# A hybrid SSM, attention and mixture-of-experts layer: fixed places for expert rows, and another order of TensorE's work in the projection chunks

**Profiler page.** How to read it: one execution, slowest core, us unless ns; L and a number is a source line. 1 busy time by engine, 2 the same in 40 slices (tenths; PEclk the granted TensorE clock), 3 DMA queues, 4 the chain that set the end, 5 groups by cost and what they waited for, 6 DMA issues and landing times.

```text
span 1747.4 us, 23011 instructions
## 1 busy us (share of the span) xinstructions
PE 1497.4 (86%) x8676; PEld 960.7 (55%) x8676; DVE 532.8 (30%) x1000; ACT 160.3 (9%) x321; POOL 242.8 (14%) x373
## 2 busy tenths in 40 slices
PE   5999999999998689879879779789778789787773
PEld 3677777777777565545545445445445445444341
DVE  6899998873101521001001001001000010110107
ACT  3011111114000200000000000000000000000001
POOL 3666666600000210000000000000000000000003
PEclk9999999999999589999989999999999899999996
DMA  6554545433594268999999999999999999999973
GB/s 176 136 146 109 148 112 142 114 106 105 184 302 149 68 227 316 417 411 397 419 408 395 418 408 403 411 408 413 393 408 417 396 406 415 410 409 414 403 281 135
DMA packets 202834, 521.34 MB, mean 298 GB/s; under 512 B 23184, under 2 KB 171760, under 8 KB 175280
## 3 DMA queue, kind: packets, MB, share of 16 engines
q1 hardware_dynamic: 187552, 487.79, 73.7%
q10 hardware_dynamic: 13120, 17.90, 3.3%
q0 software_dynamic: 2128, 15.21, 3.0%
HBM read 498.91 MB, written 21.95 MB: 298 GB/s over the span
## 4 chain that ended last, share of the span: by engine, by line
DMA 46%; PE 33%; DVE 10%; issue 4%; SPq 4%; POOL 1%; ACT 0%; DVEq 0%; ACTq 0%; POOLq 0%
DMA e_ring<-in_w_exp_up_dram 43%; PE bank L975 13%; PE bank L1264 8%; SPq L580 3%; PE bank L1195 2%; DMA e_ring<-in_w_exp_down_dram 2%; PE bank L1125 2%; DVE e_ring L1467 2%; SPq L552 1%; PE bank L1283 1%; PE bank L1017 1%; PE bank L1248 1%; PE bank L1009 1%; DVE e_ring L1471 1%; PE bank L986 1%
## 5 line engine op out<-in xcount | busy, mean ns | idle before, releaser
L1264 PE MATMUL bank<-e_ring,xT_exp 128*64 128x256 f32 x4096 | 496.9, 403 | 144.7 <-DMA e_ring<-in_w_exp_gate_dram 110.8
L1264 PEld LDWEIGHTS bank<-e_ring,xT_exp 128*64 128x64 f32 x4096 | 305.0, 145 | 347.4 <-DMA e_ring<-in_w_exp_gate_dram 133.7
L975 PE MATMUL bank<-xT,w_ring 128*128 128x288 f32 x1024 | 258.0, 411 | 0.7 <-issue 0.7
L1283 PE MATMUL bank<-e_ring,hidT 128*64 128x512 f32 x1024 | 228.0, 596 | 17.8 <-DVE hidT L1746 16.6
L975 PEld LDWEIGHTS bank<-xT,w_ring 128*128 128x128 f32 x1024 | 193.1, 191 | 56.9 <-issue 5.1
L975 PE MATMUL bank<-hT,w_ring 128*128 128x288 f32 x896 | 221.6, 408 | 0.0
L1741 DVE TENSOR_TENSOR hid<-bank,sig_exp 128x256 f32<-128x256 f32 x32 | 13.6, 424 | 627.7 <-ACT sig_exp L926 627.7
L975 PEld LDWEIGHTS bank<-hT,w_ring 128*128 128x128 f32 x896 | 170.1, 191 | 46.1
L720 POOL DMA_INDIRECT e_ring<-expert_rows_out,idx x6 | 5.5, 925 | 1075.5 <-ACT all_stored_mark L749 1074.0
L1283 PEld LDWEIGHTS bank<-e_ring,hidT 128*64 128x64 f32 x1024 | 69.6, 137 | 154.1 <-issue 118.4
L1752 DVE COPY rows<-bank 128x512 f32<-128x512 f32 x32 | 22.1, 692 | 221.7 <-PE bank L1283 221.7
(11 more groups left out here) (298 smaller groups left out, 1138.6 us busy)
## 6 DMA issues: line engine op xcount, KB each, us to landing
e_ring<-in_w_exp_gate_dram SPq DMA_DIRECT2D x64, 2048.0 KB, 24.1
e_ring<-in_w_exp_up_dram SPq DMA_DIRECT2D x64, 2048.0 KB, 25.6
e_ring<-in_w_exp_down_dram SPq DMA_DIRECT2D x64, 2048.0 KB, 26.0
w_ring<-in_w_in_dram SPq DMA_DIRECT2D x32, 1024.0 KB, 6.1
w_ring<-in_w_out_dram SPq DMA_DIRECT2D x16, 1024.0 KB, 7.0
w_ring<-in_w_ple_gate_dram SPq DMA_DIRECT2D x16, 1024.0 KB, 24.7
expert_rows_out<-hT POOLq DMA_DIRECT2D x3, 1536.0 KB, 9.5
w_ring<-in_ssm_w_glu_dram SPq DMA_DIRECT2D x4, 1024.0 KB, 5.0
```

The costliest lines, as they stand in the source:

```text
L975: last_mm = pe.matmul(out, weights(k), moving[:, k, :], start=(k == 0), stop=(k == n - 1))
L1264: mm = pe.matmul(gu[h * B:(h + 1) * B, s % 2, :], xT_exp[:, c, s // 2, :], w[:, c, h * FH:(h + 1) * FH], start=(s == 0 and c == 0), stop=( ...
L1283: mm = pe.matmul(bank[h * B:(h + 1) * B, 3 + n, :], hidT[:, c, half, :], e_ring[:, 2 * (NGU + half) + c, h * DH2 + n * 512:h * DH2 + (n + ...
```

**Timings so far.**

| what | value |
|---|---|
| time, median of 3 (lowest to highest) | 1749.11 us (1746.69 to 1752.3) |
| time of the profiled execution | 1749.11 us |
| its span in the profile | 1747.4 us |
| TensorE busy | 1497.4 us (86%) |
| VectorE busy | 532.8 us (30%) |
| GpSimd busy | 242.8 us (14%) |
| 200 to 440 us: TensorE, VectorE, GpSimd busy | 235.22, 186.49, 86.99 us |
| 200 to 440 us: share of the DMA engines, GB/s | 0.44, 119 |
| 700 to 1200 us: share of the DMA engines, GB/s | 1.02, 408 |

**Computes.**

```python
proj = x @ lw['w_in']                      # 2048 -> 4096 columns: q, k, v, u, 8 heads of 128
attn = stick_breaking(q, k_all, v_all, ...)
bu = einsum(u, b_bar); h = associative_scan(a, bu); y = einsum(h, c).real + d_skip * u
out = gelu(y) * sigmoid(gelu(y) @ w_glu + b_glu)
h = layer_norm(ALPHA * x + merged @ lw['w_out'])
moe = hier_moe(h, ...)                     # top 2 of 32 experts for each token
def expert_block(xi, e):
    hid = silu(xi @ w_gate[e]) * (xi @ w_up[e])
    return hid @ w_down[e]
x_new = layer_norm(ALPHA * h + moe + ple)
```

**Change tried.** There are three parts.

1. Each expert gets 64 rows of its own in the tensor of results (`ys_dram`), at row 64 * e, where rows were packed one expert after the other before. The store's row is no longer read from a table, VectorE computes the places with the same number of operations, and the tensor grows from 1216 to 2624 rows.
2. GpSimd issues a further DMA of zeros for each chunk (`clear_rest`, 48 rows of each of 4 experts, 1.5 MB), for the rows that a short store may leave unwritten; the zeros for further blocks move from the loop to ahead of it. ScalarE waits for all of them (`PAD_STORES`) behind the last chunk, as it waited for the fewer ones before.
3. In a chunk of TensorE `y_out(c, 0)` moves from behind the fourth projection to directly behind `bu(c, 2)`, and `bu(c, 3)` from behind the fourth projection to the chunk's end, behind the attention's last products.

```diff
-    YROWS = 2 * T + B + NOV * B
+    YROWS = (NE + NOV) * B
...
-    ys_more = ys_dram[XROWS:YROWS, :].rearrange("(b r) n -> r b n", r=B)
+    ys_more = ys_dram[NE * B:YROWS, :].rearrange("(b r) n -> r b n", r=B)
+    ys_rest = ys_dram[0:NE * B, :].rearrange("(b r) n -> r b n", r=B)[B // 4:B]
...
-        PAD_STORES = 16 * (2 + NOV // 3)
+        PAD_STORES = 16 * (1 + NOV // 3 + NCH)
...
+            def clear_rest(c):
+                n = NE // NCH
+                pool.dma_start(ys_rest[:, ds(c * n, n), :], zeros_x[B // 4:B, :].unsqueeze(1).to_broadcast([B - B // 4, n, D])).then_inc(pad_stored, 16)
...
                 table(pool, own, c, cb, tp1, tp2).then_inc(table_ready, 1)
+                clear_rest(c)
...
             pool.dma_start(xs_dram[2 * T:XROWS, :], zeros_x).then_inc(pad_stored, 16)
-            pool.dma_start(ys_dram[2 * T:XROWS, :], zeros_x).then_inc(pad_stored, 16)
+            for i in range(0, NOV, 3):
+                pool.dma_start(ys_more[:, i:i + 3, :], zeros_x.unsqueeze(1).to_broadcast([B, 3, D])).then_inc(pad_stored, 16)
+            clear_rest(0)
+            clear_rest(1)
...
                 chunk(i * 2, 0, False)
-                pool.dma_start(ys_more[:, ds(i * 3 - 3, 3), :], zeros_x.unsqueeze(1).to_broadcast([B, 3, D])).then_inc(pad_stored, 16)
                 chunk(i * 2 + 1, 1, False)
...
             def y_store(b, further):
-                row = b * B + (XROWS - NE * B) if further else act.value_load(tab[0:1, ds(b, 1)], min_val=0, max_val=2 * T)
-
...
-                        act.dma_start(ys_dram[ds(row, n), h * DH2:(h + 1) * DH2], y_exp[h * B:h * B + n, :]).then_inc(ye_stored, 16)
+                        act.dma_start(ys_dram[ds(b * B, n), h * DH2:(h + 1) * DH2], y_exp[h * B:h * B + n, :]).then_inc(ye_stored, 16)
...
                 if cur:
                     bu(c, 2, False)
+                    if prev:
+                        pe.wait_ge(y_read, c)
+                    y_out(c, 0)
                 if prev:
                     pe.wait_ge(wgt_ready, c)
...
                 if cur:
                     proj(c, 3, not prev)
-                    bu(c, 3, False)
-                    if prev:
-                        pe.wait_ge(y_read, c)
-                    y_out(c, 0)
...
+                if cur:
+                    bu(c, 3, False)
...
-            own(dve.tensor_scalar(jump, jump, float(XROWS - B), None, ALU.add))
-            own.wait()
-            own(dve.scalar_tensor_tensor(out=picked, in0=rank, scalar=float(B), in1=over_tiles(jump), op0=ALU.is_ge, op1=ALU.mult))
-            own.wait()
-            own(dve.tensor_tensor(place, place, picked, ALU.add))
+            own(dve.scalar_tensor_tensor(out=place, in0=rank, scalar=float(B), in1=over_tiles(jump), op0=ALU.is_ge, op1=ALU.mult))
+            own.wait()
+            own(dve.tensor_tensor(place, place, over_tiles(io[:]), ALU.add))
+            own.wait()
+            own(dve.scalar_tensor_tensor(out=place, in0=place, scalar=float(B), in1=rank, op0=ALU.mult, op1=ALU.add))
```

More of the change, by code:

```diff
@@ L88, in build @@
     NOV = T * 2 // B
-    assert NOV == 3 * (8 // 2 - 1)
+    assert NOV % 3 == 0
     XROWS = 2 * T + B
-    YROWS = 2 * T + B + NOV * B
+    YROWS = (NE + NOV) * B
     RW = NGRP + NE
@@ L1668, in _ @@
             own.wait()
-            own(dve.scalar_tensor_tensor(out=jump, in0=more_at, scalar=float(B), in1=first_row, op0=ALU.mult, op1=ALU.subtract))
+            own(dve.scalar_tensor_tensor(out=jump, in0=more_at, scalar=float(NE - 1), in1=io[:], op0=ALU.add, op1=ALU.subtract))
             own(dve.tensor_tensor(place, rank, over_tiles(first_row), ALU.add))
```

**Outcome.** New time over old: 1.0349, so slower.

The changed kernel takes 1809.82 us (1808.34 to 1812.04) against 1748.47 us: ratio 1.0349, 95% interval 1.0334 to 1.0365, or 61 us slower. The profiled execution took 1813.9 us, the longest of its kernel, so differences read from the profile are some 3 us larger.

A forecast was written before the change was run, and what follows sets the result against it. TensorE was taken to set the pace in the chunks, the expert stage to be bound by its weights. Sum: 1749 + 41 + 4 + 18 = 1812 us; predicted 1811 us, range 1786 to 1826.

The forecast's parts named there:

- The main cause: In the chunks, TensorE waits 7.8 us at the moved `y_out(c, 0)`, less 0.90 us saved: 6.9 us, six times, 41 us.
- The step on the zeros: Zeros of 1.5 MB a chunk, on DMA engines under half busy, were to leave the path as it is.
- the clock: Behind each of six chunk waits, idle TensorE loses granted clock: 3 us a chunk, 18 us.
- the late `bu(c, 3)`: At the chunk's end it should cost nothing, because the next projection hides the scan of tile 3.
- the first chunk: An allowance of 4 us for the first chunk, beside the 41 us for six others.
- the fixed places of the expert rows: In the expert stage, the fixed store row and new places leave the path as it is; weights stay the bound.

**Why the prediction was right in its main part, and which steps of it were off.**

The prediction was 1811 us, the time 1809.82 us. The main cause of the loss is the one it named: the early `y_out(c, 0)`. TensorE's new order as the only change made the kernel 57 us slower, of the 61 us in all. The step on the zeros failed, the clock was put a little too high, and the late `bu(c, 3)` did not do what was said of it; these errors nearly cancelled.

**The main cause: `y_out(c, 0)` stands where its input is not ready.** The prediction read from the kernel before that TensorE would reach it 7.8 us before VectorE ends tile 1, and that the fourth projection, which had covered this time, would come behind the wait. In the changed kernel the waits were 7.6 to 7.95 us in chunks 2 to 6. With TensorE's new order as the only change the kernel took 1805.94 us against 1748.89, 57 us of loss; with the order put back in the changed kernel it took 1765.9 us. With only `bu(c, 3)` moved to the chunk's end it took 1744.49 us. So it is the early `y_out` that costs. It was not moved alone; its part is what the new order loses beyond the late `bu(c, 3)`, and the profile has the waits ahead of it.

**Why tile 1 is late.** GpSimd makes the next chunk's table of rotations at that time, and VectorE is slow beside it: four scans took 4.05 us, and 1.62 us a few microseconds later, when GpSimd had ended. Chunk 1 of the changed kernel shows the same thing without a table: GpSimd was held up there until its inputs came, the scans of tile 1 took 1.62 us, the tile was done at 113.17 us and `y_out` at 114.98 us had no wait. The Trainium skill, "SBUF — State Buffer", section "SBUF: two separate sides", says that VectorE with two inputs in SBUF and a GpSimd operation that reads SBUF share a pair of ports that one of them holds for a whole instruction while the other is blocked. The durations of 4.05 and 1.62 us agree with it, and so does VectorE's operation with one input in PSUM (line 1466), which took 0.74 us beside GpSimd and 0.76 us without it; which part of the 4.05 us was blocked the records do not show.

**The idle TensorE loses its clock: right, and a little smaller than said.** The prediction put 3 us on each of six chunks, 18 us, from one place of the kernel before where the granted clock of 10 us was 0.65, that is 7 us at the lower clock. In the changed kernel the clock fell to 0.50 (1.2 GHz) in the waits of chunks 2 to 6 and stayed there for 3 to 8 us of the work behind them, 5 us in the mean. With TensorE's new order alone a chunk took 53.6 us; with products put into the wait, so that TensorE stood still there for under 0.5 us, the clock stayed at 1.00 (2.4 GHz) and a chunk took 51.1 us. So the term is 2.5 us for a chunk, 15 us for six, and 1.6 us in the first chunk, to which the prediction gave none (from its early `y_out` to its second one 19.8 us against 18.2). The time of the kernel fell only from 1805.94 to 1796.91 us, as the last chunk has no wait and paid 7.5 us for the products put there.

**The step that failed: that the zeros leave the path as it is.** The prediction held 1.5 MB a chunk against DMA engines that were under half busy. But the change also puts a burst at one point: one store of 0.5 MB and five of 1.5 MB, 8 MB, issued by GpSimd within 4 us. The share of the DMA engines at that moment is what counts, not the average:

```profile
82.00:112.00 30.00, 30.00 (x132) 21.53 (x131) 23.02 (x51) 5.85 (x13) 0.00 (x0) 1.00 1.00 208
```

This is the changed kernel from 82 to 112 us (busy times of PE, PEld, DVE, ACT and POOL, granted clock, share of the DMA engines, GB/s): the DMA engines are full. The 1 MB of weights for the last projection of chunk 1 was under way from 82.92 us on, as the chain of waits shows:

```profile
82.92 38.29 DMA w_ring<-in_w_in_dram
```

The burst also held up SyncE, which issues the loads. Its timeline has the first small load for the next table, then the one that GpSimd waited for:

```profile
83.87 32.16 SPq L516 DMA_DIRECT2D e_ring<-in_ssm_b_re_dram  x1
...
119.52 0.45 SPq L517 DMA_DIRECT2D e_ring<-in_ssm_c_im_dram  x1
```

To issue the first took 32.16 us (40.36 us with the same burst and TensorE's order put back), against 3.17 us in the kernel before and 1.00 us with the zeros spread, so the other was issued only at 119.52 us. It landed some 3 us later: GpSimd's 48.8 us were not the time of a slow load but of a late one.

With TensorE's order put back and the same burst the load of weights took 47.3 us, TensorE waited 13.4 us for it, the table of chunk 2 came late for another 4.0 us, and the kernel lost 17 us. With TensorE's order put back and the same bytes spread over the chunks the kernel took 1747.83 us against 1750.7, so the burst is the whole of it. The Trainium skill, "DMA: Bandwidth & Descriptors", section "Queues, rings and completion order", says that each DMA engine serves the queues that have work in turns. A load that takes 38 to 47 us instead of 6.2 beside a full queue of stores agrees with it, as it would with other ways of sharing; the turns themselves no trace here shows.

**Why the sum still came out.** That it came so close is in part luck. The two losses fell on the same place: the prediction charged chunk 1 with 6.9 us of wait and 3 us of clock ahead of its `y_out(c, 0)`, which it did not pay, since the burst had stopped GpSimd's table. Instead it paid 4.4 us for the late weights, and 6.6 us ahead of its second `y_out`, which stands behind the first projection of chunk 2: the late table now slowed the scan of tile 3, which the prediction had held to be hidden there. The first chunk was charged 4 us and waited 4.44 us. In the profiles the waits grew by 50.4 + 4.4 - 5.1 = 49.7 us where 45 were forecast, and TensorE's busy time by 14.4 us where the prediction had 18 us of clock; the 14.4 us fit the lower clock's price in the new order alone (some 16 us) less the 2.6 us by which the chunks ended earlier with only `bu(c, 3)` moved. That makes 64 us in the profiled execution against 63 forecast. Alone the two parts lose 57 and 17 us, together 61.

**What did cost nothing, as predicted:** the fixed places of the expert rows, which are within the 1747.83 us of the kernel with the old order and the zeros spread. The late `bu(c, 3)`, moved alone, did not cost either: 1744.49 us against 1748.89. But the next projection did not hide the scan of tile 3 altogether, as the prediction had said it would: the wait of 0.9 us ahead of `bu` became one of 1.0 us ahead of the next `y_out`.

**What to carry to other kernels.**

Before an instruction is moved forward on an engine that works in order, look up in the trace when its last input is ready: the work that it is moved past was hiding that time, and the wait is then paid in nearly every turn of the loop. A wait on TensorE also costs clock behind it, here about a third more (2.5 us on a wait of 7.9). DMA traffic that fits by its average can still delay a load if it is issued in one burst; spread over the loop and behind it the same bytes were free.

**What the runs showed of the hardware that was not expected.**

- Five stores of 1.5 MB and one of 0.5 MB issued within 4 us kept the DMA engines full for some 40 us at 208 to 215 GB/s, about half of the 408 GB/s of the expert stage, and stretched a load of 1 MB on another queue from 6.2 to 47.3 us. In the changed kernel it also made the issue of a small load on SyncE take 32.16 us instead of 3.17.
- Doing useless products in a wait made a kernel faster: 1796.91 us with them, 1805.94 without, as the granted clock stayed at 1.00. The gain was 2.5 us for each wait of 7.9 us; one chunk without a wait paid 7.5 us of it back.
- A f32 product of 128x288 shows as two records and took 14.82 / 30 = 0.49 us.
